# A hybrid attention and state-space block on one core: the four groups as a loop, and the turned q and k behind the convolution tiles

## The chip, the cores and the metric

The kernel runs on one core of one Trainium2 chip. The metric is the device time of one execution, in microseconds (us). A core has five engines that run their own instruction streams and meet at semaphores: TensorE (PE, matrix products and transposes), VectorE (DVE), ScalarE (ACT), GpSimd (POOL) and SyncE (SP), which here issues all transfers from memory.

## The reference

One layer of a streaming encoder on 512 tokens of width 1024, in float32. Cut to what matters here:

```python
u = rmsnorm(h, mix_pre_norm)
q, k, v, z, xbc, dt_raw, g_a, g_b = split(u @ w_in)
q, k = rope(q, positions), rope(k, positions)
y_attn = banded_sink_attention(q, k, v, sinks) @ w_attn_out     # 16 heads of 64, 4 kv heads, window 128
xbc = silu(causal_dwconv(xbc, conv_w, conv_b))                  # 4 taps
y_ssd = ssd_mixer(z, xbc, dt_raw, ...) @ w_ssd_out              # 32 heads of 64, 4 groups, state 128
merged = sigmoid(g_a) * y_attn + sigmoid(g_b) * y_ssd
h = h + rmsnorm(merged @ w_out)
f = causal_dwconv(rmsnorm(h) @ w_up, ...)                       # 3 taps
h = h + rmsnorm((silu(f_gate) * f_val) @ w_down)
```

Inside `ssd_mixer` the decays are exponentials of cumulative sums of `dt * a` over a chunk, and the state of a head is carried from chunk to chunk.

## The kernel before

Every weight block is loaded as float32 into `raw` (two buffers). ACT copies it in a reduced format to `whi`, DVE forms the rest `wlo = raw - whi`, and PE multiplies three times: high by high, high by low, low by high (helpers `features`, L1172, and `tokens`, L1183).

The first 460 us or so are four groups, G = 0 to 3, one for each kv head with its 4 query heads and its 8 state-space heads. A group needs 7 blocks of 1 MB or less. It works in this order on PE:

1. q, k, v and dt for all 512 tokens (blocks 0 and 1), with the previous group's last `yv` tile turned in between.
2. `conv_tiles(2)`, `(3)`, `(4)`: six tiles of features, f = 0 to 5, of B, C and x (blocks 2 to 4), 24 matmuls each.
3. After `conv_tiles(2)`: 12 transposes of the rotated q and k, `qk_rot`, into banks 0 to 2 (L1276). After `conv_tiles(3)`: the decay matmuls on `adt` (L1282) into bank 3.
4. `tok(0)` and `tok(1)`: transposes of conv tiles back to tokens, into banks 0 and 1. They wait for ACT to have emptied these banks.
5. Four tiles of 128 tokens, t = 0 to 3: the matmuls of the decay segments (`sums`), the scores, the z tile (blocks 5 and 6), the turned softmax, y, the state and the attention output. For t = 0 the first half of z comes before `scores`, then `tok(2)` to `tok(4)`, then the second half of z.

ACT and DVE follow in an order written out by hand. For each conv tile f: `tap(f)` on ACT (one product and the bias, L490), `taps(f)` on DVE (three more products, L853), `tanh(f)` on ACT (L495), `silu(f)` on DVE (L862). Between them ACT empties the banks of the turned q and k into `qB` and `kB` (L550 to L556), takes the exponential of the decays (`dec`, L562), builds the segment matrix of the next tile (`build`, L513), and copies the next weight block (`hi_next`, L439, followed by DVE's `lo_next`, L782).

The four groups are written out: `for G in range(NG): group(*divmod(G, 2))` makes four copies of the code for each engine, and all thresholds of waits in them are constants. Other parts of the kernel, such as the up projection (`up`, one copy written out and then `Fori(1, KF // 2)`), are loops on each engine, in which thresholds and some addresses are computed in registers.

DVE orders its own dependent steps with `link`: it counts a semaphore up with each and waits for the count.

Of the kernel before, what the change touches and what calls it, by code (L numbers as in the profile page):

```python
# [21 lines left out]
def hybrid_block(nc, x, positions, mix_pre_norm, w_in, attn_sinks, ssd_conv_w, ssd_conv_b, ssd_dt_bias,  # L22
# [6 lines left out]
    NT, KD = S // P, D // P  # L29
    NG = 4  # L30
# [37 lines left out]
    with ctx:  # L68
# [103 lines left out]
        s = S_  # L172
# [5 lines left out]
        def bank(b, n=512):  # L178
            return ps[:, b, 0:n]
# [14 lines left out]
        def loaded_by(i, q, per=PER_G):  # L194

            return 64 * (i * per + q // 2 + 1)
# [101 lines left out]
        def _(pool):  # L298
# [66 lines left out]
            base = count[0]  # L365
# [36 lines left out]
                    pool.wait_ge(s["yn_ok"], T)  # L402
                    pool.tensor_tensor(small[:, 17:18], small[:, 20:21], small[:, 0:1], ALU.pow).then_inc(s["yrstd"], 1)

            for G in range(NG):
                group(*divmod(G, 2))
            count[0] = base + NG * NT

            for k in range(KD - 2):
# [23 lines left out]
        def _(act):  # L433
# [46 lines left out]
            def group(i, p):  # L480
                G = i * 2 + p

                def hi_next(j, width=BLK):

                    q = PER_G * p + j + 1
                    hi(q % 2, loaded_by(i, q), G * PER_G + j, width)

                def tap(f):
                    tile_done(act, G, f)
                    act.activation(conv[:, f, :], bank(4 + f % 4), ACT.Identity, scale=cwg[:, TAPS - 1, f:f + 1],  # L490
                                   bias=cwg[:, TAPS, f:f + 1]).then_inc(s["tapped"], 1)

                def tanh(f):
                    act.wait_ge(s["conv_ok"], G * 6 + (f + 1))
                    act.activation(tanh_c[:, f % 2, :], conv[:, f, :], ACT.Tanh).then_inc(s["tanhed"], 1)  # L495
# [14 lines left out]
                def build(t):  # L510

                    for h in range(SH):
                        act.activation(seg_hi[:, h // 4, (h % 4) * P:(h % 4 + 1) * P], tri[:, :], ACT.Copy,  # L513
                                       scale=adt_hi[:, t * SH + h:t * SH + h + 1].bitcast(F32)).then_inc(s["seg_hi_ok"], 1)
# [23 lines left out]
                tap(1)  # L538
                tanh(0)
                hi_next(3)  # L540
                def halves(a):
                    return a.rearrange("p (t b c) -> p t b c", b=2, c=HD)

# [2 lines left out]
                for j in range(2):  # L546
                    act.wait_ge(s["qkT_mm"], G * 3 + (j + 1))
                    for a, r in ((0, up_), (1, dn_)):
                        for b, d in ((0, up_), (1, dn_)):
# [5 lines left out]
                act.activation(halves(kB[up_, :])[:, :, 0, :], halves(ps[up_, 2, :])[:, :, 0, :], ACT.Copy)  # L555
                act.activation(halves(kB[up_, :])[:, 1:, 1, :], halves(ps[up_, 2, :])[:, 0:NT - 1, 1, :],  # L556
                               ACT.Copy).then_inc(s["qkT_sb"], 1)
                tap(2)
                tanh(1)
                tap(3)  # L560
                act.wait_ge(s["decay_mm"], G + 1)
                act.activation(dec[:, :, :, :].rearrange("p a t h -> p (a t h)"), bank(3, 3 * NT * SH), ACT.Exp).then_inc(s["decay_ok"], 1)  # L562
                act.wait_ge(s["dt_ok"], G + 1)
                act.wait_ge(s["seg_mm"], G * 2 * NT)
                build(0)
                tanh(2)
                hi_next(4)
                tap(4)
                tanh(3)
                tap(5)  # L570
                tok(0)
                tanh(4)
                tanh(5)
# [45 lines left out]
                    act.activation(tanh_z[:, :], yv[:, :], ACT.Square, accum_out=small[:, 16:17]).then_inc(s["wsq"], 1)  # L619
                hi_next(7, BLK if p else 4 * QKV)  # L620

            for G in range(NG):
                group(*divmod(G, 2))


            act.wait_ge(s["o_sb"], NG * NT)
# [28 lines left out]
            with act.Fori(0, NG // 2) as i:  # L655
                for q in range(6):
                    r, j = divmod(q, 3)
                    n = i * 6 + (N_C2 + q)
# [110 lines left out]
        def _(dve):  # L769
            links = {"n": 0, "base": 0}  # L770

            def link(ins):

                links["n"] += 1
                ins.then_inc(s["dve_chain"], 1)
                dve.wait_ge(s["dve_chain"], links["base"] + links["n"])
# [61 lines left out]
            link(dve.tensor_scalar(sinT[:, :, 0, :], sinT[:, :, 1, :], -1.0, None, ALU.mult))  # L838
            dve.wait_ge(s["hp_ok"], 1)
            link(dve.tensor_scalar(hp[:, 1, :], hp[:, 1, :], -1.0, None, ALU.mult))  # L840

            def group(i, p):
                G = i * 2 + p
# [167 lines left out]
                norm_y(G * NT + (NT - 1))  # L1011
                lo_next(7, BLK if p else 4 * QKV)

            for G in range(NG):
                group(*divmod(G, 2))

            for k in range(KD):
                dve.wait_ge(s["split_hi"], k + 1)
# [31 lines left out]
            before = links["n"]  # L1050
            with dve.Fori(0, NG // 2) as i:
                links["n"], links["base"] = 0, i * 4 + before
                for q in range(6):
                    r, j = divmod(q, 3)
                    n = i * 6 + (N_C2 + q)
# [56 lines left out]
            before = links["n"]  # L1112
# [55 lines left out]
        def _(pe):  # L1168
# [54 lines left out]
            def group(i, p):  # L1223
                G = i * 2 + p
# [32 lines left out]
                def conv_tiles(j):  # L1257
                    sl = block_ready(j)
                    for m in range(2):
                        f = 2 * (j - 2) + m  # L1260
                        if f == 0:
                            pe.wait_ge(s["o_sb"], G * NT)
                        elif f == 1:
                            pe.wait_ge(s["y_done"], G * NT)
                        elif f == 3:
                            pe.wait_ge(s["yT_sb"], G * NT + 1)
                        elif f >= 4:
                            pe.wait_ge(s["conv_ok"], G * 6 + (f - 3))
                        features(4 + f % 4, sl, m, u).then_inc(s["conv_mm"] if m == 0 else s["blk_done"], 1)

                conv_tiles(2)
                pe.wait_ge(s["qkv_sb"], G * NT + NT)
                pe.wait_ge(s["roped"], G * NT + NT)
                for j in range(3):
# [1 line left out]
                        ins = pe.transpose(ps[:, j, t * P:(t + 1) * P], qk_rot[:, t, j * P:(j + 1) * P], ident[:, :])  # L1276
                    ins.then_inc(s["qkT_mm"], 1)

                conv_tiles(3)
                pe.wait_ge(s["dt_ok"], G + 1)  # L1280
                for j, m in enumerate((above_f, tri, ones)):
                    ins = pe.matmul(ps[:, 3, j * NT * SH:(j + 1) * NT * SH], m[:, :], adt[:, :], start=True, stop=True)  # L1282
                ins.then_inc(s["decay_mm"], 1)

                conv_tiles(4)

                def tok(f):

# [128 lines left out]
                            ins = pe.matmul(o, v, pT[:, (h % 2) * 2 + h // 2, 64 * half:64 * half + 64], start=True, stop=True)  # L1417
                    ins.then_inc(s["o_mm"], 1)

            for G in range(NG):  # L1420
                group(*divmod(G, 2))


            pe.wait_ge(s["zg_ok"], NG * NT)
# [150 lines left out]
def bass_f32_inverse(k, width):  # L1575
# [2 lines left out]
    return np.float32(1.0) / np.float32(ROPE_THETA ** (2.0 * k / width))  # L1578


_INS = ['x', 'positions', 'mix_pre_norm', 'w_in', 'attn_sinks', 'ssd_conv_w', 'ssd_conv_b', 'ssd_dt_bias',
        'ssd_a_log', 'ssd_d', 'ssd_norm', 'w_attn_out', 'w_ssd_out', 'w_out', 'mix_post_norm',
        'ffn_pre_norm', 'w_up', 'ffn_conv_w', 'ffn_conv_b', 'w_down', 'ffn_post_norm']
# [20 lines left out]
```

## Time and profile before

| | |
|---|---|
| median of 3 runs | 1083.32 us (1082.92 to 1083.37) |
| the profiled execution | 1083.32 us |
| its span in the profile | 1081.6 us |
| PE busy | 1052.6 us, 97% |
| DVE busy | 656.4 us, 61% |
| ACT busy | 455.4 us, 42% |
| POOL busy | 129.2 us, 12% |
| mean granted clock of PE | 0.998 |

The span runs from the first to the last instruction of the profiled execution; its own time includes about 1.7 us around it. A share of busy time is an average over the whole kernel. Where an engine waits, the profile names the group of instructions that ended last before it; a long wait of an engine that nobody waits for costs nothing. "issue" is time for which the profile shows no wait.

### The profile page before, as it was taken

Reading aid. Unit: us, or ns where it says so; the run is one execution under the profiler, and the core shown is the slowest. Engines: PE = TensorE matmul, PEld = TensorE weight load, DVE = VectorE, ACT = ScalarE, POOL = GpSimd, SP = SyncE. Lnnn points to the kernel's source line nnn. Section 1 sums busy time; section 2 is a strip of 40 time slices with the busy share of each in tenths; the row PEclk is TensorE's granted clock in tenths of the full one; section 3 lists DMA queues with packets and bytes.
Section 4 is the critical chain, followed back from the end, with each engine's and each line's share of the span. In section 5 each row is a group of like instructions: output and inputs, shape, how many; then the busy total and the mean of one; then the engine's idle time right before and its main releaser. Section 6 shows DMA issues by size and latency. Waiting matters only on the chain.

```text
span 1081.6 us, 13876 instructions
## 1 busy us (share of the span) xinstructions
PE 1052.6 (97%) x5313; PEld 884.4 (82%) x5313; DVE 656.4 (61%) x943; ACT 455.4 (42%) x720; POOL 129.2 (12%) x200
## 2 busy tenths in 40 slices
PE   6999999999999999999999999989999999999997
PEld 5877887788779877888888888888888888888886
DVE  6888778877886877852333233466666666651214
ACT  6565356545653565542322123463434444431112
POOL 7103200320032013200000003120000000000001
PEclk9999999999999999999999999999999999999999
DMA  6321132113302230223232343512323333323221
GB/s 192 111 68 31 45 112 72 28 45 112 87 12 79 78 117 2 78 83 112 78 117 83 111 155 121 151 39 79 113 81 110 84 107 86 107 93 111 82 75 78
DMA packets 111595, 95.40 MB, mean 88 GB/s; under 512 B 15343, under 2 KB 101691, under 8 KB 111547
## 3 DMA queue, kind: packets, MB, share of 16 engines
q1 hardware_dynamic: 111547, 94.74, 28.7%
q8 instruction: 32, 0.52, 0.2%
q14 instruction: 16, 0.13, 0.0%
HBM read 92.63 MB, written 2.10 MB: 88 GB/s over the span
## 4 chain that ended last, share of the span: by engine, by line
PE 91%; ACT 3%; DVE 2%; issue 1%; DMA 1%; POOL 1%; SPq 0%; DVEq 0%; POOLq 0%; ACTq 0%
PE ps L1178 18%; PE ps L1180 18%; PE ps L1179 18%; PE ps L1185 9%; PE ps L1187 9%; PE ps L1186 9%; PE ps L1396 3%; PE ps L1392 1%; PE ps L1344 1%; PE ps L1408 1%; PE ps L1417 1%; DVE conv L853 1%; ACT whi L439 1%; PE ps L1220 1%; PE ps L1321 1%
## 5 line engine op out<-in xcount | busy, mean ns | idle before, releaser
L782 DVE TENSOR_TENSOR wlo<-raw,whi 128x2048 fp32r<-128x2048 f32 (+1 forms) x83 | 187.1, 2255 | 214.8 <-ACT whi L439 214.8
L1178 PE MATMUL ps<-uhi,whi 128*128 128x512 f32 x640 | 250.1, 391 | 0.0
L1180 PE MATMUL ps<-uhi,wlo 128*128 128x512 f32 x640 | 249.3, 389 | 0.0
L1179 PE MATMUL ps<-ulo,whi 128*128 128x512 f32 x640 | 249.0, 389 | 0.0
L439 ACT ACTIVATE whi<-raw 128x2048 fp32r<-128x2048 f32 (+1 forms) x83 | 156.0, 1881 | 173.5 <-PE ps L1187 93.0
L1180 PEld LDWEIGHTS ps<-uhi,wlo 128*128 128x128 f32 x640 | 120.1, 188 | 25.0
L1178 PEld LDWEIGHTS ps<-uhi,whi 128*128 128x128 f32 x640 | 120.2, 188 | 24.9 <-DVE wlo L782 0.2
L1179 PEld LDWEIGHTS ps<-ulo,whi 128*128 128x128 f32 x640 | 120.2, 188 | 24.6
L1185 PE MATMUL ps<-whi,uhi 128*128 128x512 f32 (+1 forms) x320 | 121.9, 381 | 3.2 <-DVE wlo L782 1.9
L1187 PE MATMUL ps<-wlo,uhi 128*128 128x512 f32 (+1 forms) x320 | 119.1, 372 | 0.0
L1186 PE MATMUL ps<-whi,ulo 128*128 128x512 f32 (+1 forms) x320 | 118.8, 371 | 0.0
L1126 DVE SCALAR_TENSOR_TENSOR yT<-ps,fpar,yT 128x511 f32<-128x511 f32 x88 | 65.8, 749 | 37.5 <-ACT yT L739 36.0
L739 ACT ACTIVATE yT<-ps,fpar 128x512 f32<-128x512 f32 x44 | 34.2, 780 | 98.9 <-DVE fpar L1121 68.0
L1178 PE MATMUL ps<-rhi,whi 128*128 128x512 f32 x192 | 74.8, 389 | 0.0
L1180 PE MATMUL ps<-rhi,wlo 128*128 128x512 f32 x192 | 74.7, 389 | 0.0
L1179 PE MATMUL ps<-rlo,whi 128*128 128x512 f32 x192 | 74.7, 389 | 0.0
L1185 PEld LDWEIGHTS ps<-whi,uhi 128*128 128x128 f32 x320 | 60.6, 190 | 11.2 <-ACT x_tok L507 2.2
L1185 PE MATMUL ps<-whi,rhi 128*128 128x512 f32 x176 | 68.5, 389 | 0.0
L1186 PE MATMUL ps<-whi,rlo 128*128 128x512 f32 x176 | 68.5, 389 | 0.0
L1187 PE MATMUL ps<-wlo,rhi 128*128 128x512 f32 x176 | 68.5, 389 | 0.0
L1187 PEld LDWEIGHTS ps<-wlo,uhi 128*128 128x128 f32 x320 | 60.5, 189 | 7.8
L1186 PEld LDWEIGHTS ps<-whi,ulo 128*128 128x128 f32 x320 | 60.7, 190 | 6.8
(225 smaller groups left out, 1453.1 us busy)
## 6 DMA issues: line engine op xcount, KB each, us to landing
raw<-in_w_in_dram SPq DMA_DIRECT2D x24, 1024.0 KB
raw<-in_w_up_dram SPq DMA_DIRECT2D x44, 512.0 KB
raw<-in_w_down_dram SPq DMA_DIRECT2D x11, 1024.0 KB
raw<-in_w_in_dram SPq DMA_DIRECT2D x16, 512.0 KB
raw<-in_w_ssd_out_dram SPq DMA_DIRECT2D x8, 1024.0 KB
raw<-in_w_attn_out_dram SPq DMA_DIRECT2D x4, 1024.0 KB
raw<-in_w_out_dram SPq DMA_DIRECT2D x4, 1024.0 KB
yT<-in_x_dram SPq DMA_DIRECT2D x4, 512.0 KB, 5.1
```

Source lines behind the costliest of these rows:

```text
L439: act.activation(whi[sl][:, 0:width] if into is None else into, raw[sl][:, 0:width], ACT.Copy).then_inc(s["hi_done"], 1)
L739: act.activation(work[:, v, :], bank(2 * q + v), ACT.Identity, scale=fpar[:, q, FTAPS - 1, v:v + 1], bias=fpar[:, q, FTAPS, v:v + 1]).then ...
L782: dve.tensor_tensor(wlo[sl][:, 0:width] if into is None else into, raw[sl][:, 0:width], h.bitcast(F32), ALU.subtract).then_inc(s["lo_done" ...
L853: ins = dve.scalar_tensor_tensor(out=conv[:, f, sh:], in0=ps[:, 4 + f % 4, 0:S - sh], scalar=cwg[:, k, f:f + 1], in1=conv[:, f, sh:], op0= ...
L1126: ins = dve.scalar_tensor_tensor(out=work[:, v, sh:], in0=ps[:, 2 * q + v, 0:S - sh], scalar=fpar[:, q, k, v:v + 1], in1=work[:, v, sh:], ...
L1178: pe.matmul(bank(b)[:, span], hi_[:, k, c], ah[:, span], start=first and k == 0, stop=False)
L1179: pe.matmul(bank(b)[:, span], hi_[:, k, c], al[:, span], start=False, stop=False)
L1180: ins = pe.matmul(bank(b)[:, span], lo_[:, k, c], ah[:, span], start=False, stop=last and k == KD - 1)
L1185: pe.matmul(o, ah, wh, start=first, stop=False)
L1186: pe.matmul(o, al, wh, start=False, stop=False)
L1187: return pe.matmul(o, ah, wl, start=False, stop=last)
L1396: ins = pe.matmul(ps[:, 5 if t else 6, c_], decay_m[:, h, :], xdt[:, c_], start=True, stop=True)
```

## The change

Three things change.

The four groups become a loop of two passes on POOL, ACT, DVE and PE. One pass holds two groups, `group(i, 0)` and `group(i, 1)`. The thresholds of their waits and the addresses that depend on the group are computed in registers. DVE's linked steps count 150 for one pass (`PAIR_LINKS`).

On PE `conv_tiles(3)` and `conv_tiles(4)` move ahead of the transposes of q and k, and the decay matmuls follow the transposes.

On ACT the taps 2 to 5, the tanhs 1 to 3, `build(0)` and `hi_next(4)` move ahead of the evictions of q and k. `dec` comes behind these evictions.

```diff
@@ POOL, ACT, DVE and PE alike @@
-            for G in range(NG):
-                group(*divmod(G, 2))
+            with act.Fori(0, NG // 2) as i:
+                group(i, 0)
+                group(i, 1)
...
@@ ACT @@
                 hi_next(3)
+                tap(2)
+                tanh(1)
+                tap(3)
+                act.wait_ge(s["dt_ok"], G + 1)
+                act.wait_ge(s["seg_mm"], G * 2 * NT)
+                build(0)
+                tanh(2)
+                hi_next(4)
+                tap(4)
+                tanh(3)
+                tap(5)
                 def halves(a):
                     return a.rearrange("p (t b c) -> p t b c", b=2, c=HD)
...
                                ACT.Copy).then_inc(s["qkT_sb"], 1)
-                tap(2)
-                tanh(1)
-                tap(3)
                 act.wait_ge(s["decay_mm"], G + 1)
                 act.activation(dec[:, :, :, :].rearrange("p a t h -> p (a t h)"), bank(3, 3 * NT * SH), ACT.Exp).then_inc(s["decay_ok"], 1)
-                act.wait_ge(s["dt_ok"], G + 1)
-                act.wait_ge(s["seg_mm"], G * 2 * NT)
-                build(0)
-                tanh(2)
-                hi_next(4)
-                tap(4)
-                tanh(3)
-                tap(5)
                 tok(0)
...
@@ DVE @@
-            for G in range(NG):
-                group(*divmod(G, 2))
+            with dve.Fori(0, NG // 2) as i:
+                links["n"], links["base"] = 0, i * PAIR_LINKS + before
+                group(i, 0)
+                group(i, 1)
+                assert links["n"] == PAIR_LINKS, links
+            links["n"], links["base"] = before + PAIR_LINKS * (NG // 2), 0
...
@@ PE @@
                 conv_tiles(2)
+                conv_tiles(3)
+                conv_tiles(4)
                 pe.wait_ge(s["qkv_sb"], G * NT + NT)
                 pe.wait_ge(s["roped"], G * NT + NT)
...
-                conv_tiles(3)
                 pe.wait_ge(s["dt_ok"], G + 1)
                 for j, m in enumerate((above_f, tri, ones)):
...
                 ins.then_inc(s["decay_mm"], 1)
-
-                conv_tiles(4)
```

On PE before, the last two conv matmuls of a group were followed at once by the transposes `tok(0)` and `tok(1)` (L1299, 4 each) and the segment matmuls of the first tile (L1321, L1322):

```order
L1179 MATMUL ps<-ulo,whi 128x512
L1180 MATMUL ps<-uhi,wlo 128x512
L1299 MATMUL ps<-ident,conv 128x128 x8
L1321 MATMUL ps<-seg_hi,above 128x512
L1322 MATMUL ps<-seg_lo,above 128x512
```

In the change the transposes of q and k (L1285 there) and the decay matmuls (L1290) stand between, and register instructions compute the thresholds; L1305 is `tok`, and each of the first two waits for one set of evictions:

```order
L1187 MATMUL ps<-uhi,wlo 128x512
L1281 REGISTER_ALU
L1285 MATMUL ps<-ident,qk_rot 128x128 x12
L1288 REGISTER_ALU
L1290 MATMUL ps<-adt,above_f 128x32
L1290 MATMUL ps<-adt,tri 128x32
L1290 MATMUL ps<-adt,ones 128x32
L1297 REGISTER_ALU
L1305 MATMUL ps<-ident,conv 128x128 x4
L1295 REGISTER_ALU
L1297 REGISTER_ALU
L1305 MATMUL ps<-ident,conv 128x128 x4
```

The 12 transposes and 3 decay matmuls moved from among the conv matmuls to behind them. On ACT before, from the last tap of a group (L490) to the first `x_tok` copies (L507), with the two exponentials L580 and the block copy L439 between:

```order
L490 ACTIVATE conv<-ps,cwg 128x512
L505 ACTIVATE b_tok<-ps 128x512
L495 ACTIVATE tanh_c<-conv 128x512 x2
L580 ACTIVATE decay_m<-ps 128x512 x2
L439 ACTIVATE whi<-raw 128x2048
L507 ACTIVATE x_tok<-ps 128x4x128 x4
```

In the change the same place, from the last tap (L491 there) to the second tanh (L496), holds the evictions of q and k and `dec` (L571) too:

```order
L491 ACTIVATE conv<-ps,cwg 128x512
L562 ACTIVATE qB<-ps 64x4x64 x8
L566 ACTIVATE kB<-ps 64x512
L567 ACTIVATE kB<-ps 64x4x64
L568 ACTIVATE kB<-ps 64x3x64
L571 ACTIVATE dec<-ps 128x96
L504 REGISTER_ALU
L506 ACTIVATE b_tok<-ps 128x512
L495 REGISTER_ALU
L496 ACTIVATE tanh_c<-conv 128x512
```

Twelve ACT instructions stand between the last tap and `b_tok`, where there was none.

## Rows read from the trace of the kernel before

**Rows 1.** Page, busy times: us, share of the span, instructions.
```profile
PE 1052.6 (97%) x5313; PEld 884.4 (82%) x5313; DVE 656.4 (61%) x943; ACT 455.4 (42%) x720; POOL 129.2 (12%) x200
```

**Rows 2.** Waits of PE: us in total, times, longest.
```profile
PE ps L1299 <- ACT x_tok L507: 6.3, 4, 1.6
```

**Rows 3.** Timeline of ACT: start us, us, instruction, idle before it.
```profile
71.88 0.78 ACT L490 ACTIVATE conv<-ps,cwg 128x512 f32<-128x512 f32 x1 [4.15 <-PE ps L1180]
...
75.04 0.64 ACT L495 ACTIVATE tanh_c<-conv 128x512 f32<-128x512 f32 x1 [1.37 <-DVE conv L853]
```

**Rows 4.** Timeline, same stretch: DVE's rest and PE's second z half.
```profile
78.47 2.29 DVE L782 TENSOR_TENSOR wlo<-raw,whi 128x2048 fp32r<-128x2048 f32 x1
...
80.91 0.47 PE L1185 MATMUL ps<-whi,uhi 128*128 128x512 f32 x1 [0.34 <-ACT x_tok L507]
```

**Rows 5.** Chain that ended last: start us, us, what.
```profile
47.99 1.31 PE ps L1276 x12
...
60.23 0.59 PE ps L1282 x6
...
125.48 0.66 PE ps L1417 x16
```

**Rows 6.** Timeline of ACT and DVE among the conv tiles.
```profile
51.03 3.10 ACT L550 ACTIVATE qB<-ps 64x256 f32<-64x256 f32 x8
...
55.12 0.77 ACT L490 ACTIVATE conv<-ps,cwg 128x512 f32<-128x512 f32 x1
...
60.95 0.24 ACT L562 ACTIVATE dec<-ps 128x96 f32<-128x96 f32 x1
...
55.31 2.29 DVE L782 TENSOR_TENSOR wlo<-raw,whi 128x2048 fp32r<-128x2048 f32 x1
```

**Rows 7.** Timeline of the up projection: written out (to 738), in the loop.
```profile
735.71 0.69 DVE L1133 SCALAR_TENSOR_TENSOR yT<-yT 128x512 f32<-128x512 f32 x1
736.43 0.69 DVE L1136 TENSOR_TENSOR yT<-yT 128x512 f32<-128x512 f32 x1
...
752.54 0.69 DVE L1133 SCALAR_TENSOR_TENSOR yT<-yT 128x512 f32<-128x512 f32 x1 [0.79 <-ACT yT L744]
753.27 0.69 DVE L1136 TENSOR_TENSOR yT<-yT 128x512 f32<-128x512 f32 x1
...
737.16 0.63 ACT L746 ACTIVATE rhi<-yT 128x512 fp32r<-128x512 f32 x1 [2.26 <-DVE yT L1136]
...
754.09 0.63 ACT L746 ACTIVATE rhi<-yT 128x512 f32 x1 [1.58 <-DVE yT L1136]
```

**Rows 8.** Timeline of PE in the tiles 1 and 2 of the first group.
```profile
89.16 1.13 PE L1344 MATMUL ps<-kB,qB 128*128 128x128 f32 x8
...
109.84 1.10 PE L1392 MATMUL ps<-state,conv 128*128 128x512 f32 x2 [0.34 <-issue]
```

**Rows 9.** Timeline of ACT and DVE at the start of the second group.
```profile
135.42 0.60 ACT L499 ACTIVATE yT<-ps 128x512 f32<-128x512 f32 x1 [4.13 <-PE ps L1220]
...
137.93 2.29 DVE L782 TENSOR_TENSOR wlo<-raw,whi 128x2048 fp32r<-128x2048 f32 x1 [4.43 <-ACT whi L439]
```

**Rows 10.** Windows: stretch, us, busy (x) of PE, PEld, DVE, ACT, POOL, clock, DMA.
```profile
531.00:661.00 130.00, 130.00 (x575) 107.64 (x574) 43.21 (x35) 35.26 (x34) 4.41 (x3) 1.00 0.34 112
126.20:339.20 213.00, 208.15 (x1194) 176.95 (x1196) 166.88 (x296) 113.53 (x234) 41.21 (x48) 1.00 0.23 65
```

**Rows 11.** Page, queues (packets, MB, share) and issues (KB, us to landing).
```profile
q8 instruction: 32, 0.52, 0.2%
...
hp<-in_ssd_dt_bias_dram SPq DMA_DIRECT2D x1, 16.0 KB, 3.3
```

**Rows 12.** Windows with the granted clock (third value from the end).
```profile
15.40:18.80 3.40, 1.52 (x9) 1.32 (x10) 3.40 (x4) 1.51 (x5) 3.15 (x4) 1.00 0.71 154
18.80:22.20 3.40, 3.40 (x12) 3.40 (x11) 2.75 (x3) 3.32 (x3) 2.98 (x6) 0.50 0.92 244
77.50:80.90 3.40, 1.50 (x12) 1.31 (x13) 3.36 (x4) 2.59 (x5) 0.00 (x0) 1.00 0.00 0
```

More of the change, by code:

```diff
@@ L403, in group @@
                     pool.tensor_tensor(small[:, 17:18], small[:, 20:21], small[:, 0:1], ALU.pow).then_inc(s["yrstd"], 1)
-            for G in range(NG):
-                group(*divmod(G, 2))
+            with pool.Fori(0, NG // 2) as i:
+                group(i, 0)
+                group(i, 1)
             count[0] = base + NG * NT
@@ L840, in _ @@
             link(dve.tensor_scalar(hp[:, 1, :], hp[:, 1, :], -1.0, None, ALU.mult))
+            before = links["n"]
             def group(i, p):
@@ L1012, in group @@
                 lo_next(7, BLK if p else 4 * QKV)
-            for G in range(NG):
-                group(*divmod(G, 2))
+            with dve.Fori(0, NG // 2) as i:
+                links["n"], links["base"] = 0, i * PAIR_LINKS + before
+                group(i, 0)
+                group(i, 1)
+                assert links["n"] == PAIR_LINKS, links
+            links["n"], links["base"] = before + PAIR_LINKS * (NG // 2), 0
             for k in range(KD):
@@ L1418, in group @@
                     ins.then_inc(s["o_mm"], 1)
-            for G in range(NG):
-                group(*divmod(G, 2))
+            with pe.Fori(0, NG // 2) as i:
+                group(i, 0)
+                group(i, 1)
             pe.wait_ge(s["zg_ok"], NG * NT)
@@ L1578, in bass_f32_inverse @@
     return np.float32(1.0) / np.float32(ROPE_THETA ** (2.0 * k / width))
+PAIR_LINKS = 150
 _INS = ['x', 'positions', 'mix_pre_norm', 'w_in', 'attn_sinks', 'ssd_conv_w', 'ssd_conv_b', 'ssd_dt_bias',
```

## The prediction

> **What bounds the kernel now.** I read the page's busy times first. TensorE (PE) is busy 97% of the span [rows 1], so an edit costs or gains time only where it opens or closes an idle stretch of PE. I then asked who PE waits for. After the start, the largest entry is the third group of transposes at L1299. It waits on ScalarE's (ACT's) evictions, 6.3 us in 4 times, 1.6 us once per group [rows 2]. The change touches only the four groups, so it is decided there.
>
> Next I read the timeline of the first group around that wait. The conv tiles end on PE just before ACT starts the last tap at 71.88. From there one chain runs through three engines: tap; VectorE (DVE) adds its three shifted products; ACT waits 1.37 us for them and takes the second tanh at 75.04; two exponentials; the whole-block copy `whi`; DVE's rest `wlo`, which waits for it, at 78.47, 2.29 us long, to 80.76; PE's second half of the z tile at 80.91 [rows 3, 4]. Beside this chain PE idles the 1.6 us before the transposes and 0.34 us before 80.91 [rows 2, 4]. The page lays the 0.34 on an ACT eviction, but `wlo` is what ended last, 0.15 us earlier. So from the last tap to the z matmul the chain takes 80.91 - 71.88 = 9.03 us, and ACT has 1.37 us to spare in it.
>
> **The change, part one: the turned q and k.** The 12 transposes of q and k and their evictions move behind the conv tiles, and the decay matmuls stay behind the transposes. No work is added. What matters is what now stands behind the last conv tile.
>
> On PE, 1.31 us of transposes and 0.59 us of decay matmuls leave the stretch before the end of the conv tiles [rows 5]. The conv tiles therefore end 1.9 us earlier, and the chain starts 1.9 us earlier.
>
> On ACT, the eight `qB` copies and the three `kB` copies took 55.12 - 51.03 = 4.09 us in a stretch where PE had conv tiles to do [rows 6]. They now stand between the last tap and `tok(0)`, and with them the `dec` exponential (0.24 us long, of which about 0.15 shows, since neighbours overlap) [rows 6]. So 4.2 us enter the chain. The 1.37 us of ACT's wait for DVE absorb part of it, and about 0.1 more goes in overlaps that the wait had broken up. The `whi` copy then starts 4.2 - 1.5 = 2.7 us later, counted from the last conv tile. Less the 1.9 us, the z half starts 0.85 us later in the group than before. The exponentials need the seg matmuls, which now wait for `dec`, but these end about 0.4 us before ACT is ready for them, so I count nothing for that.
>
> Two smaller terms follow. PE's transposes `tok(2)` to `tok(4)` now come close before the z half, because the seg matmuls, z half and scores wait for the evictions. So ACT's `build(1)` and the softmax exponential lag a little more than the z half does: 0.15 us by the same walk along the timeline. DVE idles for that exponential already, so it passes through. I carry 1.0 us per group, 4.0 us in all. Where the cover is worse (no overlap gained, 0.24 for `dec`), it is 1.5 us per group. Where it is better, 0.5.
>
> The cover on the other side: conv tiles 3 and 4 start earlier by 1.3 us. Tile 4 needs the block that DVE has split at 55.31 + 2.29 = 57.60 [rows 6]. Its first matmul came right behind the decay matmuls, at 60.23 + 0.59, and would now come 1.9 us earlier, at 58.9. So 1.3 us are left there, and if DVE lost more than that, PE would stand.
>
> **Part two: the loop.** Four written-out groups become a loop of two passes over two groups, on PE, ACT, DVE and GpSimd. Every threshold of a wait becomes register arithmetic. Whether that shows can be read from the part of the kernel that already has it, the same code once written out and once in a loop [rows 7]. DVE's step from L1133 to L1136 starts 0.72 us after it when written out, and 0.73 in the loop: arithmetic behind a running instruction is hidden. So I take zero for DVE's 75 chained steps per group (150 in a pass of two). But where the wait itself sits on the register instruction, it shows: ACT's L746 starts 0.04 us after L1136's end at 737.12 when written out, and 0.13 after 753.96 in the loop. The place of that kind on PE's path is the copy of `oT` in each group's first tile. PE's scores at 89.16 wait for it [rows 8], 0.1 us per group, 0.4 in all. The bounds are 0 and, if every register step on DVE's path cost 0.04 us, 11 steps in each of 12 later tiles: 5.3 us. I stand near the low end, since rows 7 are the same engine and code form. This path has no slack to hide more: PE's L1392 at 109.84, which waits for DVE's `xdt` and masks, already idles 0.34 us [rows 8].
>
> The jump back happens once. Before it PE has 0.66 us of small matmuls in hand [rows 5]. From below the cost is 0: PE runs without a gap for 130 us of a loop that jumps back once [rows 10]. That stretch is 575 matmuls in two passes, though, and the new body is some 1,194 in one [rows 10], so the instructions at its head have long been passed. From above: if the head must be loaded, a 16 KB transfer took 3.3 us from issue to landing for `hp`; less 0.66 that is 2.6 [rows 11]. The instruction queue moved 32 transfers of 16 KB in 0.2% of 16 engines' span [rows 11], 0.002 x 16 x 1081.6 / 32 = 1.1 us each, without their start. I take 1.6 us, between the two. ACT idles 4.13 us and DVE 4.43 us near a group's start, so their own jumps are covered [rows 9].
>
> The Trainium skill's page "Runtime: NRT & Kernel Launch", section "Instruction fetch mechanics", says that a taken branch to a target outside the resident pages forces a DMA fetch before execution goes on. This speaks against the loop; no row of this trace shows such a jump. By the rule the term cannot be zero; without it, it would be, and the sum 1.6 us smaller.
>
> **Sum.** 4.0 + 0.4 + 1.6 = 6.0 us on the profiled execution, whose span is 1081.6 and time 1083.32. The latter equals the median of the three runs, so the 1.7 us outside the span are kept. That gives 1089.3 us.
>
> **The rivals.**
> (1) The evictions fit into waits that exist, and only the wait's name changes. For it: PE already idles 1.9 us per group there. Against: this idle is the same chain, not spare time of ACT. The time would be 1083.3 plus at most the jump: 1083.3 to 1084.9, no change.
> (2) Faster, by the 1.9 us that the chain starts earlier in each group, with nothing lost: 4 x 1.9 = 7.6 less 2.0 for the loop, 1077.7. It decides if the copies moved onto ACT cost less than 1.5 + 1.9 = 3.4 us. The rows show 4.2.
> (3) Register arithmetic shows on DVE's path between the tiles: 5.3 us more, 1094.6. For it: that path sets PE in each later tile. Against: rows 7.
> (4) TensorE's clock falls to its lower level, 1.2 GHz. PE now waits in three pieces, for the two `qB` evictions and for `dec`, some 2.2 us of waiting, with only the eight `tok` transposes in between. The granted clock was 1.00 from 15.4 to 18.8 with PE busy 1.52 us of 3.40, and 0.50 in the 3.4 us behind it; at 77.5, with 1.50 busy, it was at 1.00 [rows 12]. At half clock 12 matmuls filled 3.40 us, so a fall costs 1.7, less about 0.4 of PE's slack there: 1.3 per group, up to 5.2, 1094.5 in all four.
>
> The Trainium skill, "TensorE: Matmul & The Clock Gate", section "HAM oscillation — how this bites in real kernels", says that waits between bursts throttle the engine again and again, so that each burst starts at half clock. By it every group would pay; the 1.6 us waits in this trace did not bring it about [rows 12].
>
> **How the numbers follow.** Forecast 0.64, rivals (1) 0.07, (2) 0.03, (3) 0.11, (4) in most groups 0.15. The forecast's own range is 1086 to 1092 (parts at 0.5 and 1.5 per group, jump at 0 and 2.6); with (3) and (4) the range is 1086.2 to 1094.8. What a measurement of this kernel can tell from no change is about 0.2%, 2.2 us. Slower: the forecast, (3) and (4), 0.90. Same: (1), 0.07. Faster: (2), 0.03.
>
> **What would show it.** In the profile after: PE idle before the first `tok` transposes (about 0.4 us), before the second (about 0.9) and before the seg matmuls (about 0.9), once per group, and the 1.6 us before the third nearly gone; ACT without its wait at the second tanh; the z half 11.7 us after the last tap, not 9.0; DVE's step inside the chains unchanged; one gap of 1 to 2 us on PE between the second and the third group. Inside the loop one group takes 1.1 us longer than before. I am wrong if the z half comes no later in its group, if PE's idle time grows in the later tiles, or if the granted clock is below 1.00 behind the conv tiles.

## The result, and the profile after

The changed kernel is slower: 1100.68 us median (1098.73 to 1101.35), against 1083.34 us for the kernel before on the same chip, ratio 1.0155 with 95% interval [1.0138, 1.0173]. A second set, timed later, gave 1098.93 us and 1.0151 [1.0137, 1.0165]. The forecast was 1089.3 us, its range ended at 1094.8. The direction was right and the size was not: some 17 us instead of 6.0.

The profiled execution took 1097.28 us. Its busy times and clock row, to be read against [rows 1]:

```profile
span 1095.5 us, 14663 instructions
PE 1060.7 (97%) x5313; PEld 890.4 (81%) x5313; DVE 656.6 (60%) x943; ACT 456.8 (42%) x720; POOL 132.2 (12%) x200
PEclk8999999989999999999999999999999999999999
```

The same 5313 matmuls take 8.1 us more, and the span grew by 13.9. The 8.1 us are no added work: the clock row has a dip in its ninth slice, about 220 to 245 us, which says that matmuls ran at the lower clock there; shorter falls don't show in a row of tenths. The rest is idle time. Who PE waits for (us in total, times, longest) says where, and it answers to [rows 2]:

```profile
PE ps L1305 <- ACT qB L562: 5.3, 8, 0.9
PE ps L1192 <- issue: 4.7, 1, 4.7
PE ps L1327 <- ACT dec L571: 3.0, 4, 0.8
PE ps L1192 <- DVE wlo L784: 2.0, 3, 1.0
PE ps L1398 <- issue: 1.4, 4, 0.4
```

The 6.3 us of [rows 2] are gone. In their place stand 5.3 and 3.0 us for the evictions, and one wait of 4.7 us that names no engine: `issue`.

The timelines of the first group, ACT, DVE and PE in turn, are the new form of [rows 3] and [rows 4] (most loads and repeats left out):

```profile
69.17 0.78 ACT L491 ACTIVATE conv<-ps,cwg 128x512 f32<-128x512 f32 x1 [4.15 <-PE ps L1187]
69.85 3.11 ACT L562 ACTIVATE qB<-ps 64x256 f32<-64x256 f32 x8
...
74.56 1.15 ACT L496 ACTIVATE tanh_c<-conv 128x512 f32<-128x512 f32 x2
...
75.22 1.30 DVE L865 SCALAR_TENSOR_TENSOR conv<-tanh_c,conv 128x512 f32<-128x512 f32 x2 [2.92 <-ACT tanh_c L496]
...
71.44 0.66 PE L1305 MATMUL ps<-ident,conv 128*128 128x128 f32 x4 [0.41 <-ACT qB L562]
73.01 0.66 PE L1305 MATMUL ps<-ident,conv 128*128 128x128 f32 x4 [0.92 <-ACT qB L562]
74.52 0.49 PE L1327 MATMUL ps<-seg_hi,above 128*128 128x512 f32 x1 [0.84 <-ACT dec L571]
...
90.63 1.13 PE L1350 MATMUL ps<-kB,qB 128*128 128x128 f32 x8 [0.25 <-ACT oT L617]
```

PE's three waits are 0.41, 0.92 and 0.84 us, and ACT takes its two tanh without a wait. Those are the forecast's signs. The line that the forecast had no word for is DVE's: it stands idle for 2.92 us in front of its silus. The last row answers to [rows 8]. There PE had ended the matmuls in front at 88.53 + 0.49 = 89.02 and began at 89.16, 0.14 us later; now it waits 0.25 us:

```profile
88.53 0.49 PE L1332 MATMUL ps<-conv 128*128 128x128 f32 x2
```

The windows (stretch, us, busy of the engines, clock third from the end) show the clock before and behind the waits of group 1, behind the jump, and behind the waits of group 4. A third fall behind such waits, from 184.2 us in group 2, has no row here:

```profile
71.00:74.90 3.90, 1.73 (x11) 1.18 (x11) 1.26 (x2) 3.82 (x11) 0.00 (x0) 1.00 0.00 0
74.90:78.30 3.40, 3.40 (x11) 2.73 (x10) 2.78 (x5) 3.30 (x5) 1.97 (x2) 0.50 0.00 0
...
238.80:245.60 6.80, 4.36 (x13) 4.39 (x14) 3.94 (x4) 2.52 (x3) 0.74 (x2) 0.50 0.23 59
...
406.00:409.40 3.40, 2.98 (x9) 2.21 (x10) 1.25 (x2) 3.22 (x8) 0.00 (x0) 0.50 0.02 5
```

The chain that ended last has the jump (start us, us, what):

```profile
235.86 0.66 PE ps L1423 x16
236.52 4.72 issue
241.24 0.67 PE ps L1192
```

The 0.66 us of small matmuls are those of [rows 5]. Behind them PE stands for 4.72 us, and the matmuls that follow cost 0.33 us each instead of the 0.17 of full clock.

A ledger is easiest by groups. A group lasts from the transposes of the turned y at its head (`turn_y`) to those of the next; these starts are read from PE's timeline, and the four groups together from the first start to the last:

| kernel | group 1 | 2 (holds the jump, if any) | 3 | 4 | four |
|---|---|---|---|---|---|
| before | 106.80 | 106.80 | 106.80 | 109.19 | 429.59 |
| changed | 108.91 | 115.64 | 108.36 | 111.03 | 443.94 |

The four differences are 2.1, 8.8, 1.6 and 1.8 us. The head of the program was 0.6 us shorter. This execution, with 1097.28 us, was the fastest of the five of its set; the slower ones had a lower mean granted clock (0.986 and 0.987 against 0.988), so a ledger made from it comes out some us under the medians.

### The profile page after: what moved, and what is told of

Same layout as the page of the kernel before. It is cut to its first block, busy times and chain, and to the rows that moved or that the text cites. A ratio compares the mean times of both kernels' runs of the same rounds, so it can differ in the third digit from the quotient of the medians.

```text
span 1095.5 us, 14663 instructions
## 1 busy us (share of the span) xinstructions
PE 1060.7 (97%) x5313; PEld 890.4 (81%) x5313; DVE 656.6 (60%) x943; ACT 456.8 (42%) x720; POOL 132.2 (12%) x200
## 4 chain that ended last, share of the span: by engine, by line
PE 91%; ACT 3%; DVE 2%; issue 2%; DMA 1%; POOL 1%; SPq 0%; DVEq 0%; ACTq 0%; POOLq 0%
PE ps L1187 18%; PE ps L1185 18%; PE ps L1186 18%; PE ps L1192 9%; PE ps L1193 9%; PE ps L1194 9%; PE ps L1402 3%; PE ps L1350 1%; PE ps L1398 1%; PE ps L1414 1%; ACT qB L562 1%; PE ps L1423 1%; PE ps L1327 1%; DVE wlo L784 1%; PE ps L1328 1%
```

## The experiments

Twelve kernels ran in three sets. Each is compared with the runs of the kernel before in its own set (medians 1082.78, 1082.79 and 1083.09 us).

**First set: the two parts apart.** The moves alone: the changed kernel with its four loops over the groups written out again.

```diff
-            with pe.Fori(0, NG // 2) as i:      # the same on ACT, DVE, GpSimd
-                group(i, 0)
-                group(i, 1)
+            for G in range(NG):
+                group(*divmod(G, 2))
```

> The transposes and evictions of q and k moved as in the change, the four groups still written out. Theory A (the chain through ACT's evictions, plus TensorE's clock falling behind its new waits): about 0.9 to 1.2 us per group for the chain, 4 to 5 us, and 0.3 to 1 us for each group whose clock falls, so 4.5 to 8 us over before; PE idle 0.41, 0.92 and 0.85 us before L1305, L1305 and L1327's place in every group, no gap between groups 2 and 3. Rival B (everything beyond the forecast came from the loop, and the clock falls are its too): 3.5 to 4.5 us and a granted clock of 1.00 behind the conv tiles.

Measured: 1087.95 us, ratio 1.0042 [1.0025, 1.0059]; four groups 435.73 us, 6.1 more than before. The time lies in theory A's range, but the chain alone takes some 1.5 us per group, not 0.9 to 1.2, and the falls of the clock next to nothing, as the filled version below shows.

The loops alone: the changed kernel with ACT's and PE's steps in the order of before.

> The loop on all four engines, the order inside a group as before. Theory A: one gap of 4.7 us on PE between the second and third group, the clock at its lower level for part of the matmuls behind it (about 2 us more), and 0.1 us per group for oT: 7 to 8 us over before, none of it inside the groups. Rival C (register thresholds slow DVE's and ACT's chains): each group is longer by 0.5 us or more, 9 us and up.

Measured: 1089.4 us, ratio 1.006 [1.0044, 1.0077]; the groups with no jump 0.1 us longer, the second 7.0. That is theory A, a little under its 7 to 8 us. PE's waits and clock there:

```profile
PE ps L1192 <- issue: 4.6, 1, 4.6
...
236.76 0.66 PE L1192 MATMUL ps<-whi,uhi 128*128 128x392 f32 x1 [4.65 <-issue]
...
234.90:241.70 6.80, 4.94 (x15) 4.97 (x16) 3.82 (x6) 2.52 (x3) 0.74 (x2) 0.50 0.15 35
```

The loops alone, but with PE's written out:

```diff
-            with pe.Fori(0, NG // 2) as i:
-                group(i, 0)
-                group(i, 1)
+            for G in range(NG):
+                group(*divmod(G, 2))
```

> As the loop alone, but PE's groups written out; POOL, ACT and DVE loop. Theory A: the jump back costs only where PE makes it, since ACT and DVE wait about 4 us there: 0.4 to 0.8 us over before, and at most 1 us. Rival C: 2 us and more, spread over the groups. Rival D (the jumps of ACT and DVE last as long as PE's and are not covered): a wait of PE for the first block of the third group, 1 to 3 us.

Measured: 1083.35 us, ratio 1.0001 [0.9991, 1.0011]; a group 106.9 us, the four 429.96, 0.4 more than before. So ACT's, DVE's and GpSimd's loops, with all their register arithmetic, cost no more than the 0.1 us per group at `oT`, which the ratio can't tell from nothing. The rest of the loops' 6.6 us is PE's jump and the half clock behind it.

The moves alone, with unused matmuls in PE's three waits:

```diff
+                def fill(n):
+                    pe.wait_ge(s["conv_ok"], G * 6 + 4)
+                    for _ in range(n):
+                        pe.matmul(bank(7), uhi[:, 0, 0:P], uhi[:, 0, :], start=True, stop=True)
...
+                        fill(1 if f == 0 else 3)      # ahead of tok(0) and tok(1)
...
+                fill(3)                               # ahead of the seg matmuls
```

> As the move alone, with 7 additional matmuls per group whose result is not used, placed in PE's three new waits (1, 3 and 3 of 0.23 us each), so that PE works there instead of idling. Theory A: the granted clock stays at 1.00 behind the conv tiles and only the chain is left, 3.5 to 4.5 us over before; it beats the move alone by what the clock falls cost there (1 to 3 us). Rival B: no difference from the move alone, or slower by the added matmuls' 1.6 us per group if the waits do not hide them.

Measured: 1088.53 us, ratio 1.0054 [1.0037, 1.0071]; four groups 435.63 us, the moves alone 435.73. The clock never fell in the groups, and it made next to no difference, as rival B had it; theory A had expected 1 to 3 us less. With the moves alone the clock fell in groups 2 and 3, which took 108.27 and 108.50 us against 108.25 here, and PE's wait of 1.09 us before the z half was gone from both. This run therefore shows the chain undisturbed, ACT, DVE and PE:

```profile
67.71 0.78 ACT L490 ACTIVATE conv<-ps,cwg 128x512 f32<-128x512 f32 x1 [4.15 <-PE ps L1181]
...
75.10 1.92 ACT L439 ACTIVATE whi<-raw 128x2048 fp32r<-128x2048 f32 x1
...
73.76 2.14 DVE L863 SCALAR_TENSOR_TENSOR conv<-tanh_c,conv 128x512 f32<-128x512 f32 x2 [2.92 <-ACT tanh_c L495]
75.82 0.28 DVE L941 TENSOR_TENSOR cb_m<-ps,tri 128x128 f32<-128x128 f32 x1
76.21 1.74 DVE L950 TENSOR_TENSOR decay_m<-decay_m,cb_m 128x512 f32<-128x512 f32 x2
77.87 2.28 DVE L782 TENSOR_TENSOR wlo<-raw,whi 128x2048 fp32r<-128x2048 f32 x1
...
80.30 0.47 PE L1186 MATMUL ps<-whi,uhi 128*128 128x512 f32 x1 [1.12 <-DVE wlo L782]
```

The same place in the kernel before:

```profile
76.53 1.91 ACT L439 ACTIVATE whi<-raw 128x2048 fp32r<-128x2048 f32 x1
...
77.21 1.29 DVE L949 TENSOR_TENSOR decay_m<-decay_m,cb_m 128x512 f32<-128x512 f32 x2
```

From the last tap to `whi` it is 75.10 - 67.71 = 7.39 us; before it was 76.53 - 71.88 = 4.65. That is 2.74 later, and the forecast said 2.7. But `whi` ended at 77.02 and `wlo` began at 77.87, 0.85 us later, because DVE was still at work on what ACT's late tanh had held up. In the kernel before, `whi` ended at 78.44 and DVE's masks at 78.50, and `wlo` began at 78.47 [rows 4]: DVE was free just as it was needed, with nothing to spare.

**Second set: both parts together, and the jump.** The moves cost some 5 us, the loops some 6.6, and both together some 17, a surplus of 4 to 5 us over the sum. The changed kernel again, as control:

> The changed kernel itself, as the control for the next one. Moves alone cost 1.0042, loops alone 1.0060, the two together 1.0155 when first timed, some 5 us more than 1.0102 would be. Theory (the two parts disturb each other through the granted clock): 1.0155 again, 1098 to 1101 us, its trace with the clock at half for 3 to 4 us behind the waits of three or four groups and for some 7 us behind the jump. Rival (the surplus was scatter of that call): 1.010 to 1.012, 1094 to 1096 us.

Measured: 1098.93 us, ratio 1.0151 [1.0137, 1.0165]; four groups 444.98 us. The surplus is no scatter of the first set.

The changed kernel with the `fill` of the fourth kernel:

> The changed kernel with seven unused matmuls (128x512, into a bank free at that point) per group on PE in its three waits before tok(0), tok(1) and the seg matmuls, so that PE is busy while it waits. Theory (part of the surplus is the clock that falls behind these waits): no stretch of half clock at the conv tiles behind them, 2 to 5 us less than the control. Rival (the falls are absorbed by the z half's wait, as they were with the moves alone): the falls are gone and the time is within 1 us of the control.

Measured: 1094.95 us, ratio 1.0118 [1.0103, 1.0134]; four groups 442.02 us. The stretch behind the waits, and the wait before the z half:

```profile
71.00:74.90 3.90, 3.42 (x18) 2.32 (x18) 0.99 (x2) 3.83 (x12) 0.00 (x0) 1.00 0.00 0
74.90:78.30 3.40, 3.40 (x18) 2.80 (x17) 3.24 (x4) 3.40 (x6) 2.49 (x2) 1.00 0.02 5
...
81.42 0.50 PE L1192 MATMUL ps<-whi,uhi 128*128 128x512 f32 x1 [0.79 <-DVE wlo L784]
```

Matmuls that do nothing made the kernel 4.0 us faster, because PE kept its full clock. The intervals of the two ratios do not overlap. The surplus is thus the clock: 1.0118 is within the noise of what the moves (1.0054 with the same filling) and the loops (1.0060) give together. In the combined kernel the falls are dearer than with the moves alone, for two reasons that the groups show. Without a fall the z half waits 0.79 us here and 1.12 there, so there is less slack to swallow a fall; group 1 took 108.41 us here and 108.92 in the control, group 2 (with the jump) 114.49 and 115.47. And the control's fall in group 4 lasted 6.8 us, from 406.0, not 3.4; that group took 112.2 us, 1.5 more than with the filling. Why it lasted longer in that execution stays open; in the first profile of the changed kernel it was 3.4 us there.

The kernel before, with PE's loop over the up-projections in two rounds of five instead of ten of one:

```diff
-            with pe.Fori(1, KF // 2) as i:
-                up(i)
+            with pe.Fori(0, 2) as h:
+                for r in range(5):
+                    up(h * 5 + (r + 1))
```

> The kernel before, with PE's loop over the ten up-projections made of two rounds of five (960 matmuls in the body instead of 192); nothing else differs. Theory A (the jump back costs by how far it goes, once the body is larger than what the sequencer holds): one gap on PE of 1 to 5 us between the fifth and the sixth tile group, 1084 to 1088 us. Theory B (only a body as long as the two groups', about 2400 instructions, pays it; or matmuls still queued hide it): no gap over 0.3 us there, 1083 us.

Measured: 1083.3 us, ratio 1.0005 [0.9995, 1.0014]. This is theory B's forecast: no gap at the jump. The jump itself lasts 0.2 us in the records of PE's sequencer (the part that hands PE its instructions), as every jump of the shorter loops. Up to 960 matmuls, length alone does not cost.

The loops alone, with sixteen unused matmuls ahead of the jump:

```diff
                 group(i, 1)
+                pe.wait_ge(s["lexp"], i * (4 * NT) + 4 * NT)
+                for _ in range(16):
+                    pe.matmul(bank(2), uhi[:, 0, 0:P], uhi[:, 0, :], start=True, stop=True)
```

> The loops alone, with sixteen unused matmuls (128x512, 0.23 us each, 3.6 us in all) put on PE at the end of the loop's body, right ahead of the jump. Theory A (the sequencer takes the branch some 5 us after it has handed out the last matmul, and what is queued by then covers part of it): the gap behind the jump is 4.65 less up to 3.6 us, the clock stays full behind it, time about the loops' own or up to 2 us less. Theory B (the sequencer hands out a matmul only as the array takes it, so nothing is queued when it comes to the branch): the gap stays at 4.6 us, the clock falls as without them, and the time is 3.6 us to 7 us (two bodies' worth) above the loops alone.

Measured: 1094.68 us, ratio 1.0113 [1.0097, 1.0128]; the second group 0.9 us longer than with the loops alone, the fourth 3.6 for its own sixteen.

```profile
230.95 3.96 PE L1432 MATMUL ps<-uhi 128*128 128x512 f32 x16
237.30 0.66 PE L1192 MATMUL ps<-whi,uhi 128*128 128x392 f32 x1 [2.39 <-issue]
...
237.30:240.70 3.40, 3.40 (x10) 3.40 (x11) 2.09 (x1) 0.00 (x0) 0.00 (x0) 0.50 0.07 19
```

The sequencer's jump began at 231.07, so nearly all sixteen, to 234.91, ran while it was at its jump. The gap fell only by 2.3 us, from 4.65 to 2.39, because the jump itself took longer this time, 5.9 us instead of 4.9; the stretch of low clock behind it halved, to 3.4 us. In kind theory A holds, and theory B's premise (nothing is queued) falls. By its time it was the other way round: the kernel is some 5 us slower than the loops alone, inside theory B's 3.6 to 7, where theory A had expected no more than their own time. The matmuls at the end of the second pass, with no jump back behind them, hide nothing and cost their full 3.6 us.

**Third set: the length of a body, and DVE's chain.** The kernel before with three loops of unused small matmuls behind all its work:

```diff
+            pe.wait_ge(s["e_ok"], NT + 1)
+            for n in (1200, 1600, 2000):
+                with pe.Fori(0, 2) as i:
+                    for _ in range(n):
+                        pe.matmul(ps[:, 2, 0:64], uhi[:, 0, 0:P], uhi[:, 0, 0:64], start=True, stop=True)
```

> The kernel before with three loops of two rounds added on PE behind all its work, with bodies of 1200, 1600 and 2000 unused matmuls (128x64, into a bank nobody reads any more), while the DMA queues are idle. A loop of 960 matmuls showed no gap at its jump, the two groups' 1194 matmuls and their waits 4.65 us. Theory A (a long body has to be loaded again from its head, and the weight transfers that ran beside it were no part of it): gaps of 3 to 5 us at the jumps of all three loops, or of those above some length. Theory B (the 4.65 us came from the weight transfers running at the same time): gaps under 2 us at each. The time is longer by the added matmuls, some 300 to 500 us, and means nothing.

Measured once: 3128.21 us, some 2045 more than before, where 300 to 500 had been expected. The granted clock was 0.50 from the start of the added matmuls to the end, although PE was busy all the while, and the 9600 of them followed each other at 0.21 us:

```profile
1330.00:1334.00 4.00, 4.00 (x20) 4.00 (x21) 0.00 (x0) 0.00 (x0) 0.00 (x0) 0.50 0.01 4
```

There was no gap on PE at any of the three jumps. That is under theory B's 2 us, but it speaks neither for B nor against A, since work in hand hid the jumps. The records of the sequencer say more. The jumps back:

| body (matmuls) | kernel | weights moving | the jump lasts |
|---|---|---|---|
| 192 | before's up loop | yes | 0.2 us |
| 960 | up loop of five | yes | 0.2 us |
| 1200 | added loops | no | 3.3 us |
| 1600 | added loops | no | 3.5 us |
| 2000 | added loops | no | 3.6 us |
| 1194 | changed; loops alone | yes | 4.7 to 5.0; 4.9 us |
| 1210 | loops, sixteen ahead | yes | 5.9 us |

The step lies between 960 and 1194 matmuls. Behind it the cost hardly grows with length. In the added loops PE still had matmuls in hand for the whole 3.3 to 3.6 us; that is why no gap shows. In the groups it had 0.66 us. So a long body costs 3.3 us or more at its jump without any weight transfer (theory A's cause), and in the groups, where weights were moving, it lasted at least 1.1 us longer.

The DMA records point at what the sequencer waits for. Queue 8 moved 16 KB every 27.3 us in the added loops, which is once in 128 matmuls at 0.21 us: it feeds PE with instructions. In the up loop of five it moved nothing between 837.4 and 974.4 us, so the jump at 841.8 and the whole second round needed no new load. At each long jump it moved 16 KB, and the jump ended 1.4 us after that transfer did in the added loops, 1.5 to 1.6 us in the groups. A second transfer began only after the jump had ended. What differs is the first one's start. With the other queues idle it began 1.0 to 1.3 us after the jump did. With the weight transfers running, it began 2.2 us after it with the loops alone, 2.1 and 2.3 in the changed kernel's two traces, 3.2 with the sixteen ahead. The queues of the changed kernel from 236 to 243 us (packets, MB, share):

```profile
q1 hardware_dynamic: 2080, 1.05, 56.9%
q8 instruction: 2, 0.03, 1.8%
```

The Trainium skill, "Runtime: NRT & Kernel Launch", section "Instruction fetch mechanics", gives PE room for 128 KiB, 2048 instructions, and says that a taken branch out of the resident window waits for a DMA fetch. The table agrees, if a matmul and its weight load are two instructions, as the busy row counts them: 960 matmuls are 1920, 1194 are 2388. The same section speaks of a window of two pages too, with 256 instructions in a page; by that the jump over 960 matmuls would have waited, and it took 0.2 us, so for PE the measurement decides against the two pages.

The moves alone, with ACT's fifth tanh ahead of the `kB` copies:

```diff
                     ins.then_inc(s["qkT_sb"], 1)
+                tanh(4)
                 act.wait_ge(s["qkT_mm"], G * 3 + 3)
...
                 tok(0)
-                tanh(4)
                 tanh(5)
```

> The moves alone, with ACT's fifth tanh put between the qB copies and the kB copies, so that DVE can take its silu while it would otherwise wait 2.9 us. Theory A (with the moves DVE's queue of two silus, cb_m, masks and wlo is late, and it set the half microsecond that the forecast lacked): the z half's wait falls from 1.09 us by 0.4 to 0.9, a group takes 107.4 to 107.9 us instead of 108.27, 1.5 to 3.5 us less in all. Theory B (ACT's sum of copies sets it, as the forecast had it): a group stays at 108.2 us or more, since seg's matmuls come 0.5 us later.

Measured: 1093.97 us, ratio 1.0099 [1.0084, 1.0114]; a group 109.3 us, 1.0 more than the moves alone, and the first, where the clock stayed low for 6.8 us, 110.0.

```profile
186.86 0.47 PE L1321 MATMUL ps<-seg_hi,above 128*128 128x512 f32 x1 [1.34 <-ACT kB L568]
...
194.55 0.48 PE L1186 MATMUL ps<-whi,uhi 128*128 128x512 f32 x1
...
187.60:191.00 3.40, 3.40 (x10) 2.73 (x9) 2.87 (x4) 3.35 (x5) 2.49 (x2) 0.50 0.00 0
```

The time lies on theory B's side (108.2 us or more), but not for its reason alone. The z half's wait is gone altogether, which was theory A's sign, while the wait before the seg matmuls grew from 0.55 to 1.34 us, and the clock fell behind it in all four groups. PE's three or four waits add up to 0.3 us less than with the moves alone (0.49 + 0.94 + 1.34 against 0.49 + 0.94 + 0.55 + 1.09), and yet the group is 1.0 us longer. If the clock accounts for all of that, a fall costs an estimated 1.3 us where no later wait absorbs it. With the clock in it, the run does not tell theory A from B.

The moves alone, with DVE's `wlo` ahead of the masks:

```diff
                     if t == 0:
-                        mask_decays(range(2))
                         lo_next(5)
+                        mask_decays(range(2))
```

> The moves alone, with DVE's wlo of the z half's block ahead of its two decay masks instead of behind them. Theory A (only the z half's start matters): wlo starts when whi has ended, 0.85 us earlier, the wait before the z half falls from 1.09 to about 0.3, a group takes 107.5 us. Theory B (DVE works without a pause from the silus to the probabilities, and the tile's end hangs on all of it): the wait before the z half falls the same, but as much shows up before the y matmuls or behind them, and a group stays at 108.2 us within 0.2.

Measured: 1091.41 us, ratio 1.0084 [1.0068, 1.0099]; groups 108.7 (no fall of the clock) and 108.9 to 109.0 us. PE in the second group:

```profile
190.68 0.47 PE L1186 MATMUL ps<-whi,uhi 128*128 128x512 f32 x1
...
194.28 1.97 PE L1396 MATMUL ps<-xdt,decay_m 128*128 128x64 f32 x16 [0.59 <-DVE xdt L956]
```

Theory B, and 0.4 us beyond it: the wait before the z half goes, and comes back before the y matmuls, 0.99 us in the first group. It is DVE's whole row of work that is late, from the silus to `xdt`, not one step of it. In three of the four groups the clock fell too, so only the first group's 108.7 us is the order's alone.

The kernel before with its first tile reordered, tried as a version that might beat both. Its edits in short:

```
 ACT    +hi_next(5), tok(1) ahead of the two decay exponentials
 ACT    +softmax_exp() after six of build(1)'s eight copies
 DVE    +lo_next(5) ahead of mask_decays(range(2)); times_dt() ahead of the scores' maximum
 PE     +the state matmul ahead of turn_p()
```

> The kernel before with the first tile's steps in another order: ACT takes whi and the first x_tok eviction ahead of the decay exponentials, and softmax's exponential after six of the eight seg copies; DVE takes wlo ahead of the masks and xdt ahead of the scores' maximum; PE takes the state matmul ahead of the turned probabilities. It is tried as a version that could beat both. Expected: the 1.6 and 0.34 us waits before the tok transposes and the z half shrink to under 0.5 together; a group takes 106.3 to 106.6 us instead of 106.8, 1081 to 1082 us. Rival: DVE's work sets the tile's end, the waits only move behind the y matmuls, 1083 us.

Measured: 1082.98 us, ratio 0.9996 [0.9987, 1.0005]. The rival holds:

```profile
185.76 1.50 PE L1302 MATMUL ps<-ident,conv 128*128 128x128 f32 x12 [0.61 <-ACT x_tok L507]
...
195.53 0.34 PE L1421 MATMUL ps<-pT,qkv_sb 128*64 128x64 f32 x4 [0.69 <-ACT pT L617]
```

The 1.58 us wait shrank to 0.61, a new one of 0.69 us came behind the y matmuls, and a group takes 106.8 us as before. The kernel before stays the fastest.

## Why the prediction was wrong

The sum's three terms against what the runs showed (us over the whole kernel):

| term | forecast | measured |
|---|---|---|
| chain, four groups | 4.0 | 6.0 (435.63 - 429.59) |
| `oT`'s register step | 0.4 | 0.4 (0.1 in each group) |
| jump back | 1.6 | 4.5 to 4.7 idle and some 2 lost at half clock |
| clock behind the waits | 0 | 1.9 and 3.0 in the two traces, 4.0 by the medians |

- **The jump, the largest miss.** The step that failed is the bound from above, 3.3 less 0.66 us. I priced one 16 KB transfer from issue to landing in a quiet stretch. The jump lasted 4.97 us in the profiled run. With quiet queues it lasted 3.3 us or more, not the 3.3 at most that the bound took, and here the instruction transfer also started 1.0 to 1.4 us later, beside the weights. The 1.6 us carried was then only the middle of a range whose upper end was too low. That the difference comes from the weight transfers is argued from start times, not tried by itself.
- **What stands behind the jump** was no term at all. With the loops alone PE ran at half clock until 4.9 us after the gap's end (6.8 us in all), and the second group grew by 7.0 us: 0.1, 4.65 and the remaining 2.3. The forecast had rival (4) for the waits behind the conv tiles only and never asked what a long gap does to the clock.
- **The chain.** ACT's part was right to 0.05 us, `whi` 2.74 us later. The step that failed is "the z half starts 0.85 us later": it took DVE as ready when `whi` ends. In the kernel before that was just so. With the moves DVE waits 2.92 us for the tanh, and then has silus, `cb_m` and masks in its queue; the masks also took 1.74 us instead of 1.29. So the z half came 12.59 us after the last tap, not 11.7: 3.56 more than before, less 1.9, is 1.66, of which 1.46 reach the group's length. The term of 0.15 for ACT's later steps has no counterpart that a run shows apart; where the 0.2 us between 1.66 and 1.46 went stays open.
- **The clock, rival (4).** The forecast said 1.00 behind the conv tiles, and named anything below as its refutation. It fell, in three of four groups of the first profile. The step that failed is "the 1.6 us waits in this trace did not bring it about": that a single wait left the clock up was taken to hold for three waits with little work between them. The rival's price of 1.3 us per group was too high where the z half had a wait to lose: 0 to 0.25 us with the moves alone, 0.5 us in group 1 of the combined kernel, 1.0 in group 2, 1.5 where the fall lasted 6.8 us. The Trainium skill's rule ("TensorE: Matmul & The Clock Gate", section "HAM oscillation — how this bites in real kernels") tells of waits that are longer than the work between them. It held in kind in those groups: PE waited 2.2 us in three pieces, with 1.3 us of transposes between. It did not hold in the group that kept its clock, behind the same three waits (0.41, 0.92 and 0.85 us).
- **What held.** The waits of 0.4, 0.9 and 0.9 us, ACT's missing wait at the second tanh, the vanished 1.58 us, `oT`'s 0.1 us, register arithmetic hidden on DVE (rival (3) is refuted by the run with PE's loop written out), one gap between the second and third group. Rivals (1) and (2) fell with the evictions' 4.2 us, as argued.

How well the terms add up is seen in the groups. The changed kernel with the filled waits took 442.02 us for its four groups, 12.4 more than before. The chain and `oT` are 6.4 of that, which leaves 6.0 for the jump, where the loops alone showed 6.9: the terms agree to some 1 us and no better. The falls behind the waits add 1.9 us in the first trace (443.94) and 3.0 in the second (444.98), which makes 14.3 and 15.4. Timed by the medians the change cost 17.3 and 16.1 us. The executions behind the medians have no trace, so where their remaining 1 to 3 us went stays open.

## What to carry to other kernels

When a step is moved into a chain, walk the queue of every engine on the chain and ask which one is late afterwards. An engine that was exactly on time before is the first candidate. A loop on a program that is bound by one engine is priced by that engine's jump: how much work is queued when the jump is reached, and whether the body is longer than what the sequencer keeps; the other engines' loops were free here. And several short waits close together, or one long one, can cost more than their sum, since matmuls behind them may run at half clock.

## What the hardware showed that was not expected

- A jump back over 1194 or more matmuls took the sequencer 3.3 to 3.6 us with idle DMA queues and 4.7 to 5.9 us beside weight transfers; over 960 or fewer it took 0.2 us.
- Matmuls already handed out cover it: of a jump of 5.9 us, sixteen matmuls covered some 3.8 us and left a gap of 2.39; small ones at 0.21 us each hid 3.3 to 3.6 us completely.
- The added loops of 128x64 matmuls kept PE busy without a pause for some 2045 us, and its granted clock was 0.50 all the while.
- Seven unused matmuls per group made the changed kernel faster, 1098.93 to 1094.95 us. Where the next wait could absorb the half-clock stretch, the same matmuls changed nothing (1087.95 and 1088.53 us).
